# Memory fillers behind the scores in bank 1, exponentials signalled in halves, pooling ahead of the keys' rotation

## The diff under test

The memory filler moves from between the transposes to right behind the scores, and from bank 0 to bank 1 (the first one stays in bank 0); a semaphore of its own, `mem_read`, counts its readings, and the query projections count from `R_Q` in `proj_read`. VectorE's `rotate_bank` of unit 0 moves behind the score reductions, as in the other units. ScalarE signals the exponentials after each half, with the sinks' exponential first, and VectorE normalises half by half. The memory is normalised on ScalarE; the sines come behind the first pooling input, the rotation of the keys behind the first pooling sums, the doubling of the keys behind the second pooling input; two additions of the angle's rounding become one instruction.

```diff
-R_PQ, R_U = 26, 42
+R_Q, R_PQ, R_U = 6, 18, 34
             for u in range(2):
-                n = S_Q[u]
-                project(n, hT, n % 2, n - 1)
+                project(S_Q[u], hT, u, R_Q + u - 1)
             mix(3)
             def memory_filler(u):
-                n = S_MEM[u]
+                b = min(u, 1)
                 turns = 1 <= u <= 4
-                project(n, memT, 0, n, cols=M, used=not turns)
+                if u == 0:
+                    pe.wait_ge(proj_read, R_Q + 1)
+                else:
+                    pe.wait_ge(mem_read, u)
+                if u >= 2:
+                    pe.wait_ge(y_lo, 4 + u - 1)
+                project(S_MEM[u], memT, b, 0, cols=M, used=not turns)
...
-            def window_values(u, filler=None):
+            def window_values(u):
...
-                    if n == 1 and filler is not None:
-                        memory_filler(filler)
+                    if n == 1 and u < 7:
+                        pe.wait_ge(mem_read, u + 2)
...
                 if u == 1:
                     pe.wait_ge(y_lo, 4)
+                memory_filler(u)
                 if u >= 1:
-                    window_values(u - 1, filler=u)
+                    window_values(u - 1)
                 else:
-                    memory_filler(0)
-                project(S_Q[u + 2], hT, 0, S_Q[u + 2])
+                    pe.wait_ge(mem_read, 1)
+                project(S_Q[u + 2], hT, 0, R_Q + (u + 2 if u else 1))
             for u in range(4):
-                pe.wait_ge(proj_read, S_Q[8 + u] + 1)
+                pe.wait_ge(proj_read, R_Q + 8 + u + 1)
+                pe.wait_ge(mem_read, 8)
...
             act.activation(vT[:, :], bank[1][:, :], ACT.Copy).then_inc(proj_read, 1)
-            act.wait_ge(angles, 2)
-            act.activation(cosT[:, :], cosT[:, :], ACT.Sin).then_inc(sines, 1)
-            act.activation(sinT[:, :], sinT[:, :], ACT.Sin, scale=freq[:, 1:2]).then_inc(sines, 1)
+            act.wait_ge(mem_rooted, 1)
+            for t in range(MT):
+                act.activation(mem_sb[:, t, :], mem_sb[:, t, :], ACT.Copy, scale=rstd[:, t:t + 1]).then_inc(normed, 1)
...
                 if gi == 0:
-                    double_keys()
+                    act.wait_ge(angles, 2)
+                    act.activation(cosT[:, :], cosT[:, :], ACT.Sin).then_inc(sines, 1)
+                    act.activation(sinT[:, :], sinT[:, :], ACT.Sin, scale=freq[:, 1:2]).then_inc(sines, 1)
                 if gi == 1:
                     place_values()
+                    double_keys()
                     mix_high(0)
...
             for u in range(8):
                 split(S_Q[u + 1] + 2)
                 next_q(u)
-                if u >= 1:
-                    turn_probs(TT, 4 * (u - 1), which=(0, 1))
                 filler_out(u)
                 if u >= 1:
-                    turn_probs(TT, 4 * (u - 1), which=(2, 3))
+                    turn_probs(TT, 4 * (u - 1))
                     outputs_high(8 + u - 1, u)
                 split(S_MEM[u] + 2)
                 act.wait_ge(capped, u + 1)
                 pr = prob[u % 2]
+                act.activation(sexp[:, :], sdiff[:, :], ACT.Exp)
                 for n in range(TT):
                     for h in range(2):
-                        act.activation(pr[:, n, h, :], pr[:, n, h, :], ACT.Exp, scale=1.0,
-                                       bias=negm[:, 2 * n + h:2 * n + h + 1],
-                                       accum_out=rsum[:, 2 * n + h:2 * n + h + 1])
-                act.activation(sexp[:, :], sdiff[:, :], ACT.Exp).then_inc(expd, 1)
+                        last = act.activation(pr[:, n, h, :], pr[:, n, h, :], ACT.Exp, scale=1.0,
+                                              bias=negm[:, 2 * n + h:2 * n + h + 1],
+                                              accum_out=rsum[:, 2 * n + h:2 * n + h + 1])
+                    if n % 2:
+                        last.then_inc(expd, 1)
...
+            dve.wait_ge(std_ready, 1 + TT)
+            dve.reciprocal(rstd[:, 0:MT], std[:, 0:MT]).then_inc(mem_rooted, 1)
             for made, (dst, quarter) in enumerate(((sinT, 0.0), (cosT, 0.25))):
                 step(dve.tensor_scalar(turns, ang, 1.0 / two_pi, quarter, ALU.mult, ALU.add))
-                step(dve.tensor_scalar(turns, turns, magic, None, ALU.add))
-                step(dve.tensor_scalar(turns, turns, -magic, None, ALU.add))
+                step(dve.tensor_scalar(turns, turns, magic, -magic, ALU.add, ALU.add))
...
-            dve.wait_ge(std_ready, 1 + TT)
-            step(dve.reciprocal(rstd[:, 0:MT], std[:, 0:MT]))
-            for t in range(MT):
-                normalise(mem_sb, mem_sb, t, t)
...
             for gi in range(4):
                 window(gi)
+                if gi == 0:
+                    rotate_keys()
...
             for u in range(8):
...
-                if u == 0:
-                    rotate_bank(*turned_q)
...
-                if 0 < u < 7:
+                if u < 7:
                     rotate_bank(*turned_q)
...
-                dve.wait_ge(expd, u + 1)
-                step(dve.tensor_tensor(den[:, :], rsum[:, :], sexp[:, :], ALU.add))
-                step(dve.reciprocal(rinv[:, :], den[:, :]))
-                for n in range(TT):
-                    for h in range(2):
-                        last = dve.tensor_scalar(pr[:, n, h, :], pr[:, n, h, :],
-                                                 rinv[:, 2 * n + h:2 * n + h + 1], None, ALU.mult)
-                    last.then_inc(prob_ready, 1)
+                for j in range(2):
+                    cols = slice(4 * j, 4 * j + 4)
+                    dve.wait_ge(expd, 2 * u + j + 1)
+                    step(dve.tensor_tensor(den[:, cols], rsum[:, cols], sexp[:, cols], ALU.add))
+                    step(dve.reciprocal(rinv[:, cols], den[:, cols]))
+                    for n in (2 * j, 2 * j + 1):
+                        for h in range(2):
+                            last = dve.tensor_scalar(pr[:, n, h, :], pr[:, n, h, :],
+                                                     rinv[:, 2 * n + h:2 * n + h + 1], None, ALU.mult)
+                        last.then_inc(prob_ready, 1)
```

More of the change, by code:

```diff
@@ L217, in build @@
         turned_hi, turned_lo = sem("turned_hi"), sem("turned_lo")
-        pos_loaded, squared = sem("pos_loaded"), sem("squared")
+        pos_loaded, squared, mem_rooted = sem("pos_loaded"), sem("squared"), sem("mem_rooted")
+        mem_read = sem("mem_read")
         angles, sines = sem("angles"), sem("sines")
@@ L536, in _ @@
             for u in range(2):
-                n = S_Q[u]
-                project(n, hT, n % 2, n - 1)
+                project(S_Q[u], hT, u, R_Q + u - 1)
             mix(3)
             def memory_filler(u):
-                n = S_MEM[u]
+                b = min(u, 1)
                 turns = 1 <= u <= 4
-                project(n, memT, 0, n, cols=M, used=not turns)
+                if u == 0:
[5 more added lines that the diff above has]
+                project(S_MEM[u], memT, b, 0, cols=M, used=not turns)
                 if turns:
                     for m in range(MT):
-                        last = pe.transpose(bank[0][:, M + m * P:M + (m + 1) * P], vmT[:, m * P:(m + 1) * P],
+                        last = pe.transpose(bank[b][:, M + m * P:M + (m + 1) * P], vmT[:, m * P:(m + 1) * P],
                                             ident[:, :])
                     last.then_inc(chunk_used, 1)
-            def window_values(u, filler=None):
+            def window_values(u):
                 kv = u % 2
@@ L631, in _ @@
                 if u in (1, 2):
-                    project(S_Q[8 + u + 1], hT, 0, S_Q[8 + u + 1])
+                    project(S_Q[8 + u + 1], hT, 0, R_Q + 8 + u + 1)
                 if u == 0:
@@ L900, in _ @@
             split(S_Q[0] + 2)
-            swap(1, S_Q[0], S_Q[0] % 2)
+            swap(1, S_Q[0], 0)
             mix_high(3)
@@ L906, in next_q @@
                 if n + 1 < 8:
-                    swap(2 + n, S_Q[n + 1], S_Q[n + 1] % 2 if n == 0 else 0)
+                    swap(2 + n, S_Q[n + 1], 1 if n == 0 else 0)
                 else:
@@ L916, in filler_out, with turn_probs @@
                     act.activation(vm[:, :, (u - 1) * P:u * P],
-                                   bank[0][:, M:2 * M].rearrange("p (m c) -> p m c", m=MT), ACT.Copy)
+                                   bank[b][:, M:2 * M].rearrange("p (m c) -> p m c", m=MT), ACT.Copy)
                 if u < 4:
-                    act.activation(vmT[:, :], bank[0][:, 0:M], ACT.Copy).then_inc(proj_read, 1)
+                    act.activation(vmT[:, :], bank[b][:, 0:M], ACT.Copy).then_inc(mem_read, 1)
                 else:
-                    act.activation(kmT[:, u - 4, :], bank[0][:, 0:M], ACT.Copy).then_inc(proj_read, 1)
-            def turn_probs(count, made, which=None):
-                for n in which or range(count):
```

(20 more changed lines are left out.)

## What the kernel has to compute

```python
h = rmsnorm(x, norm1_g)
u_pool, q, k, v, qm, gate_logits = split(h @ w_in)     # 512 | 1024 | 128 | 128 | 512 | 3072 columns
y_pool = pool_mixer(u_pool)          # trailing means over 2/4/8/16 tokens minus the token, then 128x128 maps
q, k = rope(q), rope(k)              # 16 query heads, 2 key heads of 64
y_swa = swa_with_sinks(q, k, v)      # window 128: each block of 128 queries sees its own and the previous key block
km, vm = split(rmsnorm(mem, mem_norm_g) @ w_mem_kv)    # 256 memory tokens, 4 heads of 128
y_mem = softmax(qm @ km.T / sqrt(128)) @ vm
merged = sum of the three branches, each projected and multiplied by its sigmoid gate
x = x + merged @ w_out
x = x + peer(rmsnorm(x, norm2_g))    # 16384 experts, top 16 of each of 8 heads
return rmsnorm(x, final_norm_g)
```

## Baseline

| | |
|---|---|
| median of three runs | 2155.72 us |
| the profiled execution, its own time | 2155.82 us |
| its span | 2153.8 us |
| granted TensorE clock, mean | 0.986 |
| TensorE busy with matmuls | 2079.8 us, 97% |
| VectorE busy | 1200.4 us, 56% |
| ScalarE busy | 792.7 us, 37% |
| GpSimd busy | 867.3 us, 40% |

### Its profile

How to read it: one execution, slowest core, us unless ns; L and a number is a source line. 1 busy time by engine, 2 the same in 40 slices (tenths; PEclk the granted TensorE clock), 3 DMA queues, 4 the chain that set the end, 5 groups by cost and what they waited for, 6 DMA issues and landing times.

```text
span 2153.8 us, 30555 instructions
## 1 busy us (share of the span) xinstructions
PE 2079.8 (97%) x10672; PEld 1721.2 (80%) x10672; DVE 1200.4 (56%) x1903; ACT 792.7 (37%) x1143; POOL 867.3 (40%) x433
## 2 busy tenths in 40 slices
PE   7877999999999999999999999999999999999998
PEld 6656778888788888888888888888888888888886
DVE  7554412221218999787777777015555555555556
ACT  6554532322422222345445554332222222222223
POOL 5322234444334544433333333444444444444443
PEclk9988999999999999999999999999999999999999
DMA  4111132223224444446555556666555655555552
GB/s 186 59 58 41 50 113 94 95 97 98 68 88 121 139 142 144 146 117 195 195 194 187 190 194 195 210 204 223 183 184 185 222 187 185 185 208 195 181 183 106
DMA packets 109092, 325.57 MB, mean 151 GB/s; under 512 B 11264, under 2 KB 11264, under 8 KB 106880
## 3 DMA queue, kind: packets, MB, share of 16 engines
q1 hardware_dynamic: 108624, 324.06, 45.0%
q10 hardware_dynamic: 432, 1.06, 0.1%
HBM read 255.88 MB, written 69.21 MB: 151 GB/s over the span
## 4 chain that ended last, share of the span: by engine, by line
issue 47%; PE 31%; POOL 21%; DMA 1%; POOLq 0%; DVE 0%; ACT 0%; SPq 0%
PE bank L665 31%; POOL w_lo L432 20%; DMA a_in<-a_rows 1%; POOLq L429 0%; DVE x_sb L1436 0%; POOLq L439 0%; DVE x_sb L1431 0%; POOL mask L416 0%; POOL mask L414 0%; DVE wf L1410 0%; DVE wT_lo L1414 0%; ACT wT_hi L1044 0%; POOL mask L411 0%; SPq L268 0%; POOL mask L419 0%
## 5 line engine op out<-in xcount | busy, mean ns | idle before, releaser
L432 POOL TENSOR_TENSOR w_lo<-raw,w_hi 128x1024 fp32r<-128x1024 f32 (+1 forms) x418 | 863.6, 2073 | 1267.8 <-ACT w_hi L792 1267.8
L792 ACT ACTIVATE w_hi<-raw 128x1024 fp32r<-128x1024 f32 x346 | 366.7, 1060 | 1184.8 <-PE bank L459 675.6
L459 PE MATMUL bank<-hT_hi,w_hi 128*128 128x512 f32 x1488 | 590.7, 397 | 2.3 <-DVE hT_lo L1095 1.0
L459 PE MATMUL bank<-hT_hi,w_lo 128*128 128x512 f32 x1488 | 580.4, 390 | 0.0
L459 PE MATMUL bank<-hT_lo,w_hi 128*128 128x512 f32 x1488 | 579.4, 389 | 0.0
L1414 DVE TENSOR_TENSOR wT_lo<-wf,wT_hi 128x512 fp32r<-128x512 f32 x128 | 312.8, 2444 | 130.7 <-ACT wT_hi L1044 130.7
L459 PEld LDWEIGHTS bank<-hT_hi,w_hi 128*128 128x128 f32 x1488 | 279.7, 188 | 61.0 <-issue 3.9
L459 PEld LDWEIGHTS bank<-hT_hi,w_lo 128*128 128x128 f32 x1488 | 279.4, 188 | 60.0
L459 PEld LDWEIGHTS bank<-hT_lo,w_hi 128*128 128x128 f32 x1488 | 279.9, 188 | 55.7 <-issue 0.5
L665 PE MATMUL bank<-w_hi,wT_hi 128*128 128x512 f32 x1024 | 315.4, 389 | 1.0 <-DVE wT_lo L1414 1.0
L665 PE MATMUL bank<-w_lo,wT_hi 128*128 128x512 f32 x1024 | 315.2, 389 | 0.0
(11 more groups left out here) (216 smaller groups left out, 1543.1 us busy)
## 6 DMA issues: line engine op xcount, KB each, us to landing
raw<-stream SPq DMA_DIRECT2D x346, 512.0 KB, 3.5
a_rows<-abuf SPq DMA_DIRECT2D x128, 256.0 KB, 4.0
g_rows<-gstage SPq DMA_DIRECT2D x32, 1024.0 KB, 6.2
g_in<-g_rows SPq DMA_DIRECT2D x16, 2048.0 KB, 9.6
a_in<-a_rows SPq DMA_DIRECT2D x128, 256.0 KB, 3.5
x_sb<-x SPq DMA_DIRECT2D x6, 512.0 KB, 6.2
out<-x_sb SPq DMA_DIRECT2D x4, 512.0 KB, 2.6
x_sb<-x ACTq DMA_DIRECT2D x2, 512.0 KB, 6.2
```

The costliest lines, as they stand in the source:

```text
L432: last = pool.tensor_tensor(w_lo[:, k % 2, cols], raw[:, k % RAW, cols], w_hi[:, k % 2, cols].bitcast(f32), ALU.subtract)
L459: last = pe.matmul(dst, w[:, slot, k * P:(k + 1) * P], rhs[low][:, r0 + k - k0, :], start=(k == k0 and wi == 0), stop=(k == k1 - 1 and wi ...
L792: act.activation(w_hi[:, base % 2, :], raw[:, slot, :], ACT.Copy).then_inc(hi_ready, 1)
```

## Forecast, written ahead of the run

TensorE was taken to bound the kernel nearly everywhere, so its standstills count: 49.0 us of waits and slow starts + 3.0 us front - 4 us new order = 48 us, so about 2107 us, range 2097 to 2119 us.

## Timing with the edit

The kernel now needs 2.5% less time.

| | before | after |
|---|---|---|
| median of four runs | 2155.26 us | 2101.91 us |
| ratio, 95% interval | | 0.9753, 0.9736 to 0.977 |
| the profiled execution's span | 2153.8 us | 2099.6 us |
| granted TensorE clock, mean | 0.986 | 0.995 |

A forecast was written before the change was run, and what follows sets the result against it.

The forecast's parts named there:

- The cause: Up to the branch gates: fillers share bank 0, which VectorE frees late; in bank 1 all seven waits go.
- The waits and their slow starts, 37.3 + 11.7 us: Ahead of the memory fillers: seven waits for `qr`, 37.3 us, and 1.7 us slow start each, all gone: 49.0 us.
- The cost of the new order, 4 us: Window values wait behind ScalarE's filler copy and first two probability copies: 0.5 us lost in each of eight units.
- The front, 3.0 us: TensorE's wait for the first pooled tile `ub`: pooling ahead of the keys' rotation should remove its 3.0 us.
- Splitting the exponentials in two only adds slack.: In the units: no gain counted; a unit of some 15 us still holds ScalarE or VectorE, if they overlap.
- The sum: Whole kernel: 49.0 + 3.0 - 4 = 48 us faster, so about 2107 us.
- The rival: Eight units: exponentials, normalisation, copies in turn, 23.4 us a unit, 1 us more; about 2164 us; slower by over 0.2%: 0.02.

## Review

### Why the prediction was right, and where it was off

- **The cause.** It was predicted that TensorE's seven waits for accumulation bank 0 would go, because the memory fillers leave that bank. This is the main cause, and shown: with the fillers back in bank 0 and all else changed the kernel took 2132.29 us, 30.4 us more than the 2101.91 us of the change, with six waits of 22.5 us back and 8.1 us of slow starts behind them; with the fillers in bank 1 but in their old place it took 2101.84 us, the whole gain. The bank decides, not the place right behind the scores. In bank 0 the new place brought nothing either: with the exponentials signalled in halves the kernel took 2132.29 us in the new place and with the new front, and 2131.08 us in the old place and with the old front. In bank 0 the filler, which needs nothing of the new queries, had to wait until VectorE had normalised, reduced eight score tiles and read those queries out.
- **The waits and their slow starts, 37.3 + 11.7 us.** The seven waits ahead of the fillers, for VectorE's reading of the queries (`qr`), and the slow matmuls behind them were expected to go. Both went: no wait for `qr` is left in the trace, and every filler takes 2.86 us from first to last start. The slow starts were put somewhat too low, by one filler of 4.44 us: the seven took 4.12 to 5.04 us, so 12.7 us went (32.75 to 20.02 us). The granted clock in a unit rose from 0.85 to 1.00. From first to last scores the gain is 50.3 us.
- **The cost of the new order, 4 us.** The value products were expected to wait for ScalarE's copies 0.5 us in each of eight units. This term was too large: they wait 2.4 us in seven units (0.46 us in a middle one), 2.2 us of it between first and last scores. The units gave 50.3 us where 45 us were forecast. Of the 5.3 us between, 1.8 us are this term, 1.0 us the slow starts and 0.4 us a wait of the transposes for VectorE that was not in the sum; the rest, some 2 us, no row here assigns.
- **The front, 3.0 us.** Pooling ahead of the keys' rotation was expected to remove the 3.0 us wait for the first pooled tile. It went, and the first scores came 3.6 us earlier, 0.4 us of which was there already when the first projection began. With the old front put back alone (memory normalised on VectorE, keys rotated ahead of the first pooling sums) the kernel took 2106.59 us, 4.7 us more; in its trace the clock was 0.50 for 3.7 us behind that wait, which it was not in the profiled run of the kernel before. The Trainium skill's page "TensorE: Matmul & The Clock Gate", section "What's actually happening", says that the clock has two levels, 1.2 and 2.4 GHz, and that the slow start varies from run to run. The traces agree: the granted clock was 0.50, the lower level, in one and 1.00 in another behind the same 2.99 us.
- **"Splitting the exponentials in two only adds slack."** True of the changed kernel: with one signal put back for all the exponentials of a unit it took 2101.07 us, the same. But it hid how the parts depend on each other: in the kernel before, the halves alone gave 26.8 us (2131.08 against 2157.91 us). There VectorE's normalisation of the probabilities lies on the way to bank 0, and in halves it takes 2.48 us instead of 4.07 us and begins earlier; the seven waits fell from 37.3 to 20.7 us. That is also why putting the fillers back into bank 0 cost 30 us and not the 39 us that were expected of it. The bank move and the halves cure the same wait, so their gains do not add: 26.8 us for the halves alone, nothing for them behind the bank move.
- **The sum** was 48 us and 2107 us (2155.72 less 48 is 2107.7); measured were 53.4 us and 2101.91 us. The rival, exponentials, normalisation and copies strictly in turn at 23.4 us a unit and 2164 us in all, was priced against a unit of 22.4 us, a stretch of the trace that ends short of the next scores; against the 23.12 us from scores to scores it would have been 0.3 us a unit, about 2158 us. It did not come about: a unit takes 15.55 us, with ScalarE busy 11.61 us and VectorE 9.13 us of it beside TensorE's 14.99 us. Nothing of the gain was given back, since the last 1874.6 us of both executions hold the same TensorE work to 0.2 us.

### What to carry to other kernels

Before moving work in time, look at which buffer it waits for: a filler that shares an accumulation bank with the work that it is to hide waits for the reader of that work. Two changes that shorten the same wait do not add, so a part that is worth nothing in the new kernel may have been worth half the gain in the old one, and only runs with one part taken away and with one part alone show both. Behind a wait of several microseconds count the slow start of TensorE as well: here it was 1.3 to 2.2 us for each of seven fillers.

### What the runs showed of the hardware

VectorE's multiplication of one 128x256 tile by a column varied sevenfold, and the slow ones lay beside GpSimd's subtractions. The normalisation in the kernel before, between 60 and 240 us (count, minimum, median and maximum ns):

```profile
L1225 DVE TENSOR_SCALAR prob<-prob,rinv x61: 340/353/2444, 85.7 to 239.3; 128x256 f32<-128x256 f32 x61
```

and after:

```profile
L1236 DVE TENSOR_SCALAR prob<-prob,rinv x64: 339/348/830, 75.9 to 185.4; 128x256 f32<-128x256 f32 x64
```

The median is nearly the same; the longest fell from 2.44 to 0.83 us when the halves moved most of the normalisation ahead of GpSimd's subtractions. That it was the halves is seen in two other runs: with the halves alone in the kernel before the longest was 0.82 us, and in the changed kernel with one signal it was 2.44 us. The score reductions, which read an accumulation bank and a tile, keep their 0.47 to 0.48 us beside the same subtractions. The page "GPSIMD Engine Reference" of the Trainium skill, section "Specifications", says that GpSimd shares its SBUF interfaces with VectorE, with contention when a VectorE instruction runs in a two-port mode or has two SBUF inputs. The slow multiplications beside GpSimd fit that; no run here shows which mode they ran in.

The clock behind a wait of 2.8 to 3 us was not settled by the wait's length: behind 2.99 us it was 0.50 in one run and 1.00 in another, and in the trace with the halves alone it was 0.50 behind one wait of 2.80 us and 1.00 behind the next of 2.80 us. Behind the six waits of 5.7 us in the kernel before, the filler started slowly each time (4.12 to 5.04 us from first to last start).
